# The end of a decoder step redone: output projections in halves between the sample's cache tiles, an early split in place, the sample's projection grown along, prompt sums on VectorE

**Profile.** One profiled execution on the slowest core, in us unless ns is written; L12 is line 12 of the kernel. 1 busy time (PEld: TensorE's weight loads), 2 busy tenths in 40 slices (PEclk: granted clock), 3 DMA queues, 4 the chain that ended last, 5 costly groups with the idle time before them and its releaser, 6 DMA issues.

```text
span 1223.0 us, 25979 instructions
## 1 busy us (share of the span) xinstructions
PE 1139.6 (93%) x11200; PEld 1004.1 (82%) x11200; DVE 556.2 (45%) x1517; ACT 427.5 (35%) x883; POOL 212.3 (17%) x96
## 2 busy tenths in 40 slices
PE   7999999599689999999999999999999999967996
PEld 6878886399589998998888999888899888856656
DVE  4898999789621204234211632410614410363324
ACT  6465445643343334233223332321422422411122
POOL 0000000000033232232122222132223122222200
PEclk9999999799899999999999999999999999989997
DMA  9989999819979996899889599998599858638662
GB/s 372 333 329 316 366 364 358 304 64 373 338 286 375 397 378 215 300 354 388 300 329 394 200 369 359 356 335 335 215 356 369 302 209 298 236 139 315 251 226 95
DMA packets 67682, 372.92 MB, mean 305 GB/s; under 512 B 11632, under 2 KB 14576, under 8 KB 64880
## 3 DMA queue, kind: packets, MB, share of 16 engines
q1 hardware_dynamic: 67568, 371.27, 82.4%
HBM read 353.61 MB, written 192.21 MB: 446 GB/s over the span
## 4 chain that ended last, share of the span: by engine, by line
PE 79%; DMA 9%; DVE 7%; ACT 2%; issue 1%; SPq 0%; POOL 0%; DVEq 0%; ACTq 0%
PE pairA L517 11%; PE pairB L517 11%; PE pairA L518 9%; PE pairB L518 8%; DMA ring<-k_tiles 5%; DMA landing<-w_units 4%; PE pairC L719 4%; PE pairC L560 4%; PE pairA L527 3%; PE pairB L527 3%; PE pairA L528 3%; PE pairB L528 2%; PE pairA L903 2%; PE pairC L672 2%; PE pairB L903 2%
## 5 line engine op out<-in xcount | busy, mean ns | idle before, releaser
L1261 POOL TENSOR_TENSOR w_lo<-landing,w_hi 128x1024 fp32r<-128x1024 f32 x84 | 200.6, 2388 | 912.6 <-ACT w_hi L981 574.3
L981 ACT ACTIVATE w_hi<-landing 128x1024 fp32r<-128x1024 f32 x82 | 86.6, 1056 | 393.9 <-PE pairB L518 203.9
L1620 DVE COPY v_nat<-pairA 128x512 f32<-128x512 f32 x12 | 8.3, 692 | 234.6 <-PE pairA L787 234.6
L517 PE MATMUL pairA<-act_hi,w_hi 128*128 128x320 f32 x304 | 98.2, 323 | 0.0
L517 PE MATMUL pairB<-act_hi,w_hi 128*128 128x320 f32 x304 | 98.1, 323 | 0.0
L517 PE MATMUL pairA<-act_lo,w_hi 128*128 128x320 f32 x304 | 94.8, 312 | 0.0
L517 PE MATMUL pairB<-act_lo,w_hi 128*128 128x320 f32 x304 | 94.8, 312 | 0.0
L517 PE MATMUL pairA<-act_hi,w_lo 128*128 128x320 f32 x304 | 94.7, 312 | 0.0
L517 PE MATMUL pairB<-act_hi,w_lo 128*128 128x320 f32 x304 | 94.7, 312 | 0.0
L518 PE MATMUL pairB<-act_hi,w_lo 128*128 128x256 f32 x304 | 85.5, 281 | 0.0
L518 PE MATMUL pairA<-act_lo,w_hi 128*128 128x256 f32 x304 | 85.4, 281 | 0.0
(11 more groups left out here) (424 smaller groups left out, 2876.5 us busy)
## 6 DMA issues: line engine op xcount, KB each, us to landing
kept<-cache SPq DMA_DIRECT2D x64, 2040.0 KB, 15.9
landing<-w_units SPq DMA_DIRECT2D x120, 512.0 KB, 9.5
ring<-k_tiles SPq DMA_DIRECT2D x104, 512.0 KB, 6.5
ring<-v_tiles SPq DMA_DIRECT2D x104, 512.0 KB, 6.1
kept<-cache SPq DMA_DIRECT2D x16, 2016.0 KB, 11.9
kept<-cache SPq DMA_DIRECT2D x8, 960.0 KB, 8.6
kv_new<-kT SPq DMA_DIRECT2D x24, 288.0 KB, 7.2
kv_new<-vT SPq DMA_DIRECT2D x24, 288.0 KB, 6.9
```

The lines of the kernel that those rows point to most:

```text
L517: pe.matmul(tok(s, 0, SPLIT), lhs, x[:, k, 0:SPLIT], start=first, stop=last)
L981: act.activation(w_hi[:, m % 2, :], landing[:, m % LAND, :], ACT.Copy).then_inc(hi_done, 1)
L1261: return pool.tensor_tensor(dst, src, hi.bitcast(F32), ALU.subtract)
```

**Timings so far.**

- median of 3 runs: 1224.28 us (1224.07 to 1230.81)
- the profiled execution: 1224.84 us, span from first to last instruction 1223.0 us
- PE busy, in the span: 1139.6 us (93%)
- DVE, ACT, POOL busy: 556.2, 427.5, 212.3 us
- chain that ended last: PE 79%, DMA 9%, DVE 7%, ACT 2%

**Computes.**

```
h   = einsum('btd,de->bte', x, w_in)            # q, k, v of three window groups, and z
o_g = attention of group g over its window      # prompt: its own keys; sample: cache rows and its new keys
o   = sum over groups, weighted by their softmax denominators
y   = einsum('bte,ed->btd', o * silu(z), w_out)
out = layer_norm(ALPHA * x + y, norm_g[1], norm_b[1])
```

**Change tried.**

- The last chunk's `q_fill`s move into the last group's second half, reading `q_new` directly; the last group's hand-over copies (`hand_over`) fall away.
- PE's order behind the group loop: five key tiles, then the last chunk's attention without tiles in it, then the projections in halves (`prompt_half`), with 3 to 5 tiles behind each half and the sample's first six chunks of the same unit (`sample_unit`) behind each whole, read from `landing`. Their last two chunks, which need the sample's attention, come after the eighth projection; for the first four units those weights are loaded once more, in one ring slot.
- A landing slot is refilled only when its sample unit is done (`sample_part`).
- The split of the eight chunks starts before the last attention chunk is done: ACT copies three chunks ahead of its last probability copies, and the low parts are written over `res` (`res_low` has its address). The projections' results go to a new tensor `xs`.
- Score banks: the projections use both halves of pair B, the sample's scores A and C.
- DVE adds up the eight chunks of `xs` (`x_all`), and PE sums that once. The sample's norm sums chunks on DVE (`tensor_reduce`) and then needs one matmul for each of its two sums; its steps lie among the prompt's.

```diff
-TAIL_AT = (0, 7, 13, 19, 26, 31, 35, 39, 43)
-TAIL_LOADS = (8, 14, 20, 26)
+TAIL_FIRST = 5
+TAIL_AT = (8, 11, 14, 18, 22, 26, 30, 34, 39, 42, 46, 49, 52, 52, 52, 52)
+TAIL_LOADS = (15, 22, 30, 38)
...
-        res = sb("res", [P, KC, NT])
+        with ExitStack() as whole:
+            res = sb("res", [P, KC, NT], where=whole)
+        res_low = sb("res_low", [P, KC, NT], F32R)
...
-            for t in range(TILES_HG + LAND):
+            for t in range(TILES_HG + 1):
                 load_tiles((HG - 1) * TILES_HG + t + 1)
                 if t in TAIL_LOADS:
-                    n = N_OUT1 + LAND + TAIL_LOADS.index(t)
-                    load_unit(n, n % LAND)
+                    m = LAND + TAIL_LOADS.index(t)
+                    sp.wait_ge(sample_part, m - LAND + 1)
+                    load_unit(N_OUT1 + m, m % LAND)
...
-            attention_end(KC - 1, lambda: key_tiles(HG - 1, 0, 0, TAIL_AT[1]))
...
-            def prompt_unit(m):
+            def prompt_half(m, half):
...
+            def sample_unit(m, ks):
+                for k in ks:
+                    if ks[0] and m < LAND:
+                        w = ring[:, (HG * TILES_HG) % RING, (2 * m + k - KC + 2) * P:(2 * m + k - KC + 3) * P]
+                    else:
+                        w = landing[:, m % LAND, k * P:(k + 1) * P]
+                    mm = pe.matmul(DD[:, m * NS:(m + 1) * NS], w, res[:, k, 0:NS], start=m == 0 and k == 0,
+                                   stop=k == KC - 1, skip_group_check=True)
+                return mm
+            tiles(0, TAIL_FIRST)
+            attention_end(KC - 1, lambda: None)
+            at = TAIL_FIRST
             for m in range(KC):
-                prompt_unit(m)
-                if m:
-                    prompt_sum(m - 1)
...
+                for half in range(2):
+                    prompt_half(m, half)
+                    tiles(at, TAIL_AT[2 * m + half])
+                    at = TAIL_AT[2 * m + half]
...
+                sample_unit(m, range(KC - 2)).then_inc(sample_part, 1)
+            tile_ready(HG, 0)
             pe.wait_ge(sot_out, HG * 4)
+            for m in range(LAND + 1):
+                sample_unit(m, (KC - 2, KC - 1))
+            pe.wait_ge(x_added, KC - 1)
+            pe.matmul(DD[:, 512:512 + SEQ], ones[:, :], x_all[:, :], start=True, stop=True).then_inc(ln_sum, 1)
...
+            for k in range(3):
+                mid1_high(k)
             even_out(KC - 1, 2)
             even_out(KC - 1, 3)
-            act.wait_ge(o_out, KC)
+            for k in range(3, KC - 1):
+                mid1_high(k)
+            act.wait_ge(o_out, KC)
+            mid1_high(KC - 1)
...
+            mid1_low(1)
             odd_out(KC - 1, 2)
             odd_out(KC - 1, 3)
-            q_fill(hg, 0, 2)
+            mid1_low(3)
+            mid1_low(5)
             gate_out(KC - 1)
+            mid1_low(7)
...
+            dve.tensor_reduce(y_norm[:, 2, :], ys_sq.rearrange("p k n -> p n k"), mybir.AxisListType.X, ALU.add)\
+                .then_inc(sample_out, 1)
```

More of the change, by code:

```diff
@@ L277, in build @@
         res_done = sem("res_done")
+        x_added = sem("x_added")
+        sample_part = sem("sample_part")
         mid1_hi_done = sem("mid1_hi_done")
@@ L708, in value_tiles @@
             def value_tiles(hg, bh, lo_, hi_):
-                if lo_ == 0 and bh:
+                last = hg == HG - 1
+                at = 512 * bh if last else 0
+                if lo_ == 0 and last and bh == 0:
+                    pe.wait_ge(ss_max, HG * 2)
+                elif lo_ == 0 and bh:
                     pe.wait_ge(so_own, hg * 2 + 1)
@@ L935, in _ @@
-            tiles(TAIL_AT[KC], 45)
-            prompt_sum(KC - 1)
-            tiles(45, 48)
-            prompt_squares(0, 4)
-            tiles(48, 50)
-            prompt_squares(4, KC)
-            def sample_units(units_, ks):
-                at = 0 if ks[0] == 0 else 512
-                for m in units_:
-                    w = landing[:, m % LAND, :] if m >= LAND else ring[:, ((hg + 1) * TILES_HG + m) % RING, :]
-                    if m < LAND and ks[0] == 0:
-                        tile_ready(hg, TILES_HG + m)
-                    for k in ks:
-                        mm = pe.matmul(DD[:, at + m * NS:at + (m + 1) * NS], w[:, k * P:(k + 1) * P], res[:, k, 0:NS],
-                                       start=k == ks[0], stop=k == ks[-1])
-                return mm
@@ L955, in _ @@
-            pe.wait_ge(p_cols, 2 * HG * (1 + NG))
-            sample_units(range(LAND, KC), range(KC - 2))
-            tiles(50, TILES_HG)
-            rows_to_columns(hg, 1)
-            sample_units(range(LAND), range(KC - 2)).then_inc(proj_done, 1)
-            pe.wait_ge(sot_out, HG * 4)
-            sample_units(range(KC), range(KC - 2, KC)).then_inc(proj_done, 1)
-            pe.wait_ge(sample_out, 3)
-            for k in range(KC):
-                mm = pe.matmul(C[:, 0:NS], ones[:, :], ys[:, k, :], start=k == 0, stop=k == KC - 1)
@@ L966, in _ @@
-            mm.then_inc(ln_sum, 1)
-            pe.wait_ge(sample_out, 6)
-            for k in range(KC):
-                mm = pe.matmul(C[:, 512:512 + NS], ones[:, :], ys_sq[:, k, :], start=k == 0, stop=k == KC - 1)
-            mm.then_inc(ln_sqsum, 1)
+                if half:
+                    mm.then_inc(proj_done, 1)
+            def sample_unit(m, ks):
[7 more added lines that the diff above has]
+                return mm
@@ new lines, in _ @@
+            tile_ready(HG, 0)
+            pe.wait_ge(sot_out, HG * 4)
+            for m in range(LAND + 1):
+                sample_unit(m, (KC - 2, KC - 1))
+            pe.wait_ge(x_added, KC - 1)
+            pe.matmul(DD[:, 512:512 + SEQ], ones[:, :], x_all[:, :], start=True, stop=True).then_inc(ln_sum, 1)
+            for m in range(LAND + 1, KC):
+                mm = sample_unit(m, (KC - 2, KC - 1))
+            mm.then_inc(proj_done, 1)
+            for k in range(KC):
+                pe.wait_ge(ln_sq, k + 1)
+                pe.matmul(A[:, 0:SEQ], ones[:, :], sq1[:, k % 2, :], start=k == 0, stop=k == KC - 1).then_inc(ln_sqsum, 1)
@@ L973, in _ @@
+            pe.wait_ge(sample_out, 4)
+            pe.matmul(A[:, 512:512 + NS], ones[:, :], y_norm[:, 0, :], start=True, stop=True).then_inc(ln_sum, 1)
+            pe.wait_ge(sample_out, 8)
+            pe.matmul(A[:, 512 + NS:512 + 2 * NS], ones[:, :], y_norm[:, 2, :], start=True, stop=True).then_inc(ln_sqsum, 1)
         @block.scalar
@@ L1689, in group @@
                     normalise(ch, 3)
-                    if ch:
+                    if ch and hg < HG - 1:
                         if first:
@@ new lines, in _ @@
+            own_heads(hg, 1)
+            prompt_residual(6)
+            gate_rows(hg, 1)
+            prompt_residual(7)
+            over = lambda x: x.unsqueeze(1).to_broadcast([P, KC, NS])
+            dve.wait_ge(ln_mean, 1)
+            for k in range(KC):
+                dve.tensor_tensor(xs[:, k, :], xs[:, k, :], neg_mean1[:, :], ALU.add).then_inc(ln_cent, 1)
+            dve.wait_ge(proj_done, UNITS + 1)
+            dve.wait_ge(sample_out, 2)
+            dve.tensor_tensor(ys[:, :, :], ys[:, :, :], DD[:, 0:KC * NS].rearrange("p (k n) -> p k n", k=KC), ALU.add)\
+                .then_inc(sample_out, 1)
@@ L1769, in _ @@
+            dve.wait_ge(sample_out, 3)
+            dve.tensor_reduce(y_norm[:, 0, :], ys.rearrange("p k n -> p n k"), mybir.AxisListType.X, ALU.add)\
+                .then_inc(sample_out, 1)
+            dve.wait_ge(sample_out, 5)
+            dve.tensor_tensor(ys[:, :, :], ys[:, :, :], over(y_norm[:, 1, :]), ALU.add).then_inc(sample_out, 1)
+            dve.wait_ge(ln_std, 1)
+            dve.reciprocal(rstd1[:, :], std1[:, :]).then_inc(ln_rstd, 1)
             dve.wait_ge(sample_out, 7)
-            dve.reciprocal(rstd1[:, 0:NS], std1[:, 0:NS]).then_inc(sample_out, 1)
@@ L1775, in _ @@
+            dve.wait_ge(sample_out, 11)
+            for k in range(1, KC, 2):
                 dve.tensor_scalar(ys[:, k, :], ys[:, k, :], vec[:, k, V_G1:V_G1 + 1], vec[:, k, V_B1:V_B1 + 1],
```

217 lines of the change are left out of this document (113 added, 104 removed).

**Forecast.** TensorE's chain was taken to bound the span nearly everywhere; hand-over -13.8, middle +4.7 and end -15.9 gave -25.0, span 1198.0 and a time of 1199.2 us, 2.0% faster, range 1191 to 1208.

**After the run.** Faster: a run takes 1.7% less time than it did.

The changed kernel takes 1205.31 us (median; 1203.46 to 1207.94) beside 1226.57 us (1224.07 to 1230.81) for the kernel before on the same chip: a ratio of 0.9828, 95% interval 0.9801 to 0.9855, 1.7% faster. 1199.2 was predicted, with a range of 1191 to 1208. The profiled execution took 1204.91 us, its span 1203.1.

A forecast was written before the change was run, and what follows sets the result against it.

The forecast's parts named there:

- Hand-over: From the group loop's end to the first projection matmul: start at 1079.0, 13.8 us earlier than 1092.8.
- GpSimd beside VectorE: In the hand-over, GpSimd's first subtraction beside VectorE's last normalising rows and the split behind them: 1 us taken.
- the mixes: On TensorE before the first projection: two near mixes at 0.6 us each and the class mix at 3.2.
- The rival of a late split chain: Hand-over: VectorE, GpSimd and ScalarE take turns, four subtractions 1 us dearer each, the first half waits; 1203.2 us, chance 0.10.
- Middle, work: First projection to the eighth's end: TensorE's projections, tiles, turns, sample units and switching, 84.7 us.
- Middle, tile waits: First projection to the eighth's end: waits for ring tiles of 2.5 us, at the full transfer rate, from 0 to 8.
- The rival with 8 us: Tile supply bounds the middle, with 8 us of tile waits instead of 2.5; 1204.7 us, chance 0.15.
- End: From the eighth projection's end to the span's end: 31.8 us, against 47.7 before.
- Code ahead of the tail: Everything before the loop's end: no change, the loop's end staying at 1068.4.
- Half clock in the middle: Rival: more gaps between halves put the projections' matmuls at 1.2 GHz, 37 us over all 192; 1236 us, chance 0.04.
- The prediction's bar, no wait over 2 us: Middle, against the half clock: no gap over 2 us expected on TensorE, and no ring-tile wait above 2.
- the adds into x_all cost nothing: Middle: seven VectorE rows of 0.6 to 0.7 us stand where VectorE waits for the next projection.

The follow-up runs named there:

- fills back: Changed kernel with the last head group's three q_fills put back behind VectorE's last normalising, without the four hand-over copies; 1211.9 us.
- late split: Changed kernel with the early split undone, high and low parts made only after the last gated chunk; 1204.9 us.
- copies first: Changed kernel with VectorE's first early split (chunk 1) queued behind its two copies of probsT instead of ahead of them; 1201.4 us.
- half tiles: Changed kernel loading only the first half of the columns of each last-group key and value tile, with the same work on TensorE; 1197.5 us.
- sums on TensorE: Changed kernel with VectorE's seven additions into x_all undone, TensorE summing each chunk with a matmul of ones; 1209.2 us.
- spread again: Changed kernel with probsT copies ahead of the first split, tiles stretched to the eighth projection, weight loads and turns later; 1204.9 us.
- gap: Changed kernel with two more tiles used in TensorE's wait for probsT, the rest re-spread, turns to columns half a projection later; 1203.8 us.

**Why the prediction was right, point by point.**

*Hand-over: 10.6 predicted, 9.4 measured.* Right in its mechanism, and the size partly by luck. VectorE's queue was what to clear: fills back costs 6.8. For GpSimd beside VectorE 1 us was set aside, and 1.9 was spent, 0.8 on the normalising row and 1.1 on the split; the mixes, 4.4 priced, took 2.9, since the price of the class mix was that of a row at half clock. The two errors go against each other. What the prediction did not price is that the early split in front of the copies of probsT takes back half of its own gain (late split, copies first). The rival of a late split chain did not come: even with the split wholly late, the start moved 1.4 us, not 4.

*Middle, work: 84.7 predicted, 84.6 measured* with half tiles, where nothing else is left. The count by rows of before held, and not only in sum: the projections with their cuts took 46.9 (46.7 counted), key tiles and sets 10.9 (10.2), value tiles and sets 15.3 (14.9), sample units with theirs 9.4 (10.3), turns 2.2 (2.6), each to the start of the next row.

*Middle, tile waits: 2.5 predicted, 6.5 measured.* This is the term that was mis-sized, and it is most of the error in the tail. The step was "the full rate; slots are refilled all the time", chosen from bounds of 0 to 8. The rate in the dense part was 312 to 345 GB/s and not 369, and 1080 to 1090 went by at half use, since three tiles a half projection leave the ring full. The rival with 8 us was nearer to it, at a chance of 0.15.

*End: 31.8 predicted, 31.5 measured*, the same to 0.1 us in nine of the thirteen traces. The `tensor_reduce` was 0.2 us dearer than taken on this path, and the steps ahead of it, the last projection to the end of the reciprocal, 0.6 cheaper (19.1 for 19.7).

*Code ahead of the tail: no change predicted, 2.7 us later in the profiled execution.* The shift is there before any instruction that the diff moves: VectorE's copies of `v_nat` stand at 869.54 in the trace of before and at 872.45 after. Over the traces the loop's end lies between 1065.0 and 1075.4. It goes in part with half clock, most of it in the first 600 us: summed over stretches of 10 us up to 1060, the clock takes 13.7 us in the trace that is earliest and 20.5 in the latest. But it takes 17.1 in both that the prediction and the result rest on, and in the second trace of the changed kernel, which stands 4.4 us before the first; what shifts these against one another stays open.

With these, 1198.0 - 1.2 + 3.9 - 0.3 + 2.7 is 1203.1, the span measured. Whether the 2.7 us have to do with the change isn't shown: two traces of the changed kernel lie further apart. By the medians of the result the gain is 21.3 us.

*Half clock in the middle.* Given 0.04. It didn't come in the first trace, it came for 3.4 us in the second, and it came in full with the tiles in whole batches. The time given to this rival, 1236, is by chance what that run took. The prediction's bar, no wait over 2 us, was no safe one: 1.70 us at 1125.91 was followed by half clock.

*What was only argued*: the end's 16.2 us are read off the two traces; but for the prompt sums no run undoes a part of it. And that the adds into x_all cost nothing. They do hide: in the changed kernel's trace no matmul waits for VectorE between the first projection and the sum over x_all. But four of the seven take 2.73 us beside GpSimd's weight rows instead of 0.69:

```profile
1114.34 2.73 DVE L1763 TENSOR_TENSOR x_all<-x_all,xs 128x512 f32<-128x512 f32 x1
```

**What to carry to other kernels.**

Where two resources are within a tenth of each other, price the second by its rate in the dense part and not by its best window: the work of the middle was right to 0.1 us, and its whole error sat in the supply. Spreading waits can be worth more than the waits themselves, since a batch that empties its ring can bring half clock upon the matmuls behind it; the same tiles in whole batches turned a gain of 1.7% into a loss of 0.6%. And a row that is read for its price should be looked up with its granted clock: the class mix was 1.3 us too dear by that alone. Before work is moved ahead, look at which queue it is put in front of: the early split gave back half of its gain by standing ahead of two copies that TensorE was waiting for.

**What the runs showed of the hardware.**

- Half clock is not set by the length of a wait alone. After 1.72 us of waiting for probsT the class mix took 3.56 us in one trace (sums on TensorE, row below) and 1.95 in six others with the same wait; after 0.83 us the clock fell in spread again, after 1.77 us it stayed in gap.

```profile
1074.99 1.38 PE L787 MATMUL pairD<-probsT,v_nat 128*64 128x128 f32 x16 [1.72 <-DVE probsT L1641]
1076.10 3.56 PE L795 MATMUL pairD<-probsT,v_nat 128*64 128x128 f32 x32
```

- The recorded waits of matmuls (4.8 us) and of weight loads (8.4) bracketed the loss to tiles (6.5), and a table that lowered the former by 1.5 us, at the price of a new wait of 0.89, did not move the middle.
- Two traces of the same kernel lie 4.4 us apart at the loop's end with the same 17.1 us lost to half clock ahead of it, and all thirteen of the changed kernel and its variants lie within 10; over the thirteen the loss to half clock there, mostly around 200 to 350 us, runs from 13.7 to 20.5.
